# Updates of the sample states from 32 token rows each, with one block pattern of 512 columns

**Trace summary.** One profiled execution on the slowest core, in us unless ns is written; L12 is line 12 of the kernel. 1 busy time (PEld: TensorE's weight loads), 2 busy tenths in 40 slices (PEclk: granted clock), 3 DMA queues, 4 the chain that ended last, 5 costly groups with the idle time before them and its releaser, 6 DMA issues.

```text
span 2857.9 us, 57832 instructions; the slowest of 8 cores (2831.1 to 2857.9 us)
## 1 busy us (share of the span) xinstructions
PE 2609.4 (91%) x18963; PEld 1739.1 (61%) x18963; DVE 1485.4 (52%) x3262; ACT 917.9 (32%) x2487; POOL 331.1 (12%) x278
## 2 busy tenths in 40 slices
PE   5788989999989999989679799999999999999997
PEld 4577767778767777767567544544544454445543
DVE  5666776776766667668455323344234422443245
ACT  5735454565545464455321101200000000000004
POOL 3100000001100001111122100101110111101102
PEclk9999989999989999999868789999999999999999
DMA  9544243244342435554547884656744675467643
GB/s 226 130 77 73 51 74 65 61 68 77 68 67 58 66 56 62 57 68 58 132 136 206 208 153 96 94 64 76 89 52 52 74 89 65 40 74 89 74 43 135
DMA packets 517420, 250.47 MB, mean 88 GB/s; under 512 B 364649, under 2 KB 488453, under 8 KB 513418
## 3 DMA queue, kind: packets, MB, share of 16 engines
q0 software_dynamic: 307152, 105.00, 33.8%
q1 hardware_dynamic: 209838, 140.73, 19.2%
q10 hardware_dynamic: 144, 1.05, 0.1%
HBM read 302.02 MB, written 49.71 MB: 123 GB/s over the span
## 4 chain that ended last, share of the span: by engine, by line
PE 81%; DVE 7%; issue 4%; DMA 4%; ACT 3%; SPq 1%; DVEq 0%; POOL 0%; ACTq 0%; POOLq 0%
PE pb L1351 12%; PE pb L1791 12%; PE pb L1787 12%; PE pb L1800 12%; PE pb L1766 4%; PE pb L1385 4%; PE pb L1303 4%; PE pb L1293 3%; PE pb L1287 2%; DVE tmb L2342 2%; PE pb L1623 1%; PE pb L1517 1%; PE pb L1510 1%; DMA xs<-xin 1%; PE pb L1655 1%
## 5 line engine op out<-in xcount | busy, mean ns | idle before, releaser
L1351 PE MATMUL pb<-hT,w 128*128 128x348 bf16 (+1 forms) x2976 | 521.5, 321 | 34.0 <-DVE K L2345 14.2
L1351 PEld LDWEIGHTS pb<-hT,w 128*128 128x128 bf16 x2976 | 292.0, 101 | 176.5 <-issue 41.2
L2342 DVE TENSOR_TENSOR fft<-sil,pb 128x512 bf16<-128x512 f32 x132 | 73.2, 555 | 605.5 <-PE pb L1791 605.5
L1787 PE MATMUL pb<-h2t,wg 128*128 128x512 bf16 (+1 forms) x2112 | 364.7, 326 | 0.0
L1791 PE MATMUL pb<-h2t,wu 128*128 128x512 bf16 (+1 forms) x2112 | 364.7, 326 | 0.0
L2316 ACT ACTIVATE sil<-pb 128x512 f32<-128x512 f32 x132 | 64.8, 491 | 928.9 <-PE pb L1787 928.9
L1800 PE MATMUL pb<-wd,fft 128*128 128x512 bf16 x1584 | 344.0, 379 | 0.7 <-DVE x L2342 0.7
L2342 DVE TENSOR_TENSOR x<-x,pb 128x512 f32<-128x512 f32 x396 | 269.8, 687 | 70.4 <-PE pb L1800 70.1
L1787 PEld LDWEIGHTS pb<-h2t,wg 128*128 128x128 bf16 x2112 | 179.4, 98 | 168.3
L1791 PEld LDWEIGHTS pb<-h2t,wu 128*128 128x128 bf16 x2112 | 178.9, 98 | 166.1
L1800 PEld LDWEIGHTS pb<-wd,fft 128*128 128x128 bf16 x1584 | 154.5, 98 | 185.3 <-issue 1.6
(11 more groups left out here) (391 smaller groups left out, 3852.5 us busy)
## 6 DMA issues: line engine op xcount, KB each, us to landing
w<-w_in POOLq DMA_DIRECT2D x52, 512.0 KB, 7.3
wg<-w_gate POOLq DMA_DIRECT2D x44, 512.0 KB, 7.3
wu<-w_up POOLq DMA_DIRECT2D x44, 512.0 KB, 9.6
wd<-w_down POOLq DMA_DIRECT2D x11, 2048.0 KB, 21.5
xs<-xin SPq DMA_DIRECT2D x17, 1024.0 KB, 7.9
xs<-xin SPq DMA_DIRECT2D x36, 256.0 KB, 2.9
y<-yb SPq DMA_DIRECT2D x9, 1024.0 KB, 3.9
gbc<-GRd SPq DMA_DIRECT2D x32, 256.0 KB, 4.0
```

The source lines that it names most:

```text
L1351: ins = pe.matmul(b[:, 0:n + 4], W3[:, kc, :], hT3[:, kc, t0:t0 + n + 4], start=(kc == 0), stop=(kc == 15))
L1787: ins = pe.matmul(b[:, 0:n], wg[:, kc, :], H2T3[:, kc, t0:t0 + n], start=(kc == 0), stop=(kc == 15))
L2342: done(dve.tensor_tensor(out, a, b, op), *what)
```

**Starting point.**

| what | value |
|---|---|
| time, median of 3 runs | 2863.46 us (2859.87 to 2864.76) |
| the profiled execution | 2859.67 us, span of its slowest core (1) 2857.9 us |
| spans of the 8 cores | 2831.1 to 2857.9 us |
| mean granted TensorE clock of the 8 cores | 0.943 to 0.952 |
| TensorE busy | 2609.4 us, 91% of the span |
| VectorE / ScalarE / GpSimd busy | 52% / 32% / 12% |
| DMA, mean over the span | 88 GB/s |

**Reference program.**

```python
def step(S, inp):                      # gated DeltaNet, per head: S is 128 x 128 for each sequence
    u_i, w_i, qk_i, qd_i, kd_i, gl_i = inp
    v_new = u_i - jnp.einsum('bhcd,bhde->bhce', w_i, S)
    o = jnp.einsum('bhcd,bhde->bhce', qd_i, S) + jnp.einsum('bhij,bhje->bhie', qk_i, v_new)
    S = S * gl_i[..., None, None] + jnp.einsum('bhcd,bhce->bhde', kd_i, v_new)
    return S, o
...
chunk_states = jnp.einsum('nbhjs,nbhjp->nbhps', Bc * jnp.exp(a_last - Acum)[..., None], xdt)
...
def step(h, inp):                      # state-space heads: h is 64 x 128 for each sequence
    cd, st, al = inp
    y_off = jnp.einsum('bhis,bhps->bhip', cd, h)
    return h * al[..., None, None] + st, y_off
```

**Patch.** Each update matmul takes only the 32 partitions that hold the tokens of its four sequences. Inside these 32 rows the pattern of masks is the same for each group of four sequences, so one operand of 4 x 128 = 512 columns is enough, where 16 x 128 = 2048 columns were written. The pattern of four columns (`RM4`) is made at the start by three small additions on GpSimd. The planner's assumed duration of the two GpSimd steps goes from 3.6 to 1.27 us. The number of matmuls, their 512 columns, the PSUM banks and VectorE's additions stay.

```diff
-        p.add(L, ('sxz', h), 3.6, r, [(A, ('sxk', h))] + ([(P, ('su', h - 1, 3))] if h else [(P, ('y', 12, 15))]))
+        p.add(L, ('sxz', h), 1.27, r, [(A, ('sxk', h))] + ([(P, ('su', h - 1, 3))] if h else [(P, ('y', 12, 15))]))
...
-        p.add(L, ('bz', g), 3.6, r, [(A, ('sbt',)), (S, ('ssl',), 4.5)] + ([(P, ('shu', 3, 3))] if g else []))
+        p.add(L, ('bz', g), 1.27, r, [(A, ('sbt',)), (S, ('ssl',), 4.5)] + ([(P, ('shu', 3, 3))] if g else []))
...
+    RM4 = S_.take("rm4", 4)
...
-    SXZ = M.take("sxz", 2048)
+    SXZ = M.take("sxz", 512)
...
-    BZ = M.take("bz", 2048)
+    BZ = M.take("bz", 512)
...
-            put(pe.matmul(b, tl(SKT, h), tl(SXZ, s4, 512), start=True, stop=True), 'su', h, s4)
+            put(pe.matmul(b, tl(SKT, h)[32 * s4:32 * s4 + 32, :], SXZ[32 * s4:32 * s4 + 32, :], start=True, stop=True), 'su', h, s4)
...
-            put(pe.matmul(b, tl(SXW, b_), tl(BZ, s4, 512), start=True, stop=True), 'shu', b_, s4)
+            put(pe.matmul(b, tl(SXW, b_)[32 * s4:32 * s4 + 32, :], BZ[32 * s4:32 * s4 + 32, :], start=True, stop=True), 'shu', b_, s4)
...
+        pool.wait_ge(*C.at('rm'))
+        for i in range(3):
+            rm_ = RM[:, 4 * i:4 * i + 4] if i == 0 else RM4
+            done(pool.tensor_tensor(RM4, rm_, RM[:, 4 * i + 4:4 * i + 8], ALU.add), 'rm4', i)
+            pool.wait_ge(*C.at('rm4', i))
...
-        rm = RM.unsqueeze(2).to_broadcast([128, 16, 128])
+        rm = RM4.unsqueeze(2).to_broadcast([128, 4, 128])
...
-            done(pool.tensor_tensor(v3(SXZ, 16), SXK[h % 2].unsqueeze(1).to_broadcast([128, 16, 128]), rm, ALU.mult), 'sxz', h)
+            done(pool.tensor_tensor(v3(SXZ, 4), SXK[h % 2].unsqueeze(1).to_broadcast([128, 4, 128]), rm, ALU.mult), 'sxz', h)
...
-            done(pool.tensor_tensor(v3(BZ, 16), tl(SBT, g).unsqueeze(1).to_broadcast([128, 16, 128]), rm, ALU.mult), 'bz', g)
+            done(pool.tensor_tensor(v3(BZ, 4), tl(SBT, g).unsqueeze(1).to_broadcast([128, 4, 128]), rm, ALU.mult), 'bz', g)
```

**Predicted.** TensorE was taken as the bound most of the time between about 1455 and 1655 us. Terms of 2.5 and 2 to 4 us were summed as 5 to 7 us less: 2863.5 - 6.5 = 2857 us, range 2838 to 2876.

**After the run.** The edit cost 2.3% of the run time.

The changed kernel took 2928.46 us (median), the kernel before 2864.11 us; the ratio is 1.0229 (95% interval 1.0211 to 1.0247), so it is 2.3% or some 65 us slower. The profiled execution took 2927.45 us, the span of its slowest core (3) is 2925.9 us, and the mean granted clock of the cores lay between 0.914 and 0.918, where before it lay between 0.943 and 0.952.

The account below looks back on a forecast made before the run.

Parts of the forecast that it names:

- The step that failed: Update matmuls, sample-state stage: 512 columns kept, so records stay 0.59 to 0.67 us, as fewer rows do not shorten a stream.
- The other side: 100 us before 1600 us: quarter-row updates may lower TensorE's clock, 0.78 to 0.65, 20 us more, 2880 us; slower 0.24.
- The estimate of 0.9 to 1.3 us a copy: GpSimd copies at a quarter of the columns: 0.9 to 1.3 instead of 3.61 us, about 2.5 us less, ten times.
- 2.5 us for that copy: Last GpSimd copy, the only one standing on the chain with its full 3.62 us: 2.5 us less.
- some of it was to be given back: Stores and loads meeting would give back some of the 5 to 7 us gained; no size stated.
- The term for the gaps: Sample-state stage: copies that come earlier may let the planner close a few more gaps, 2 to 4 us.
- Overlap: Update and state-space matmuls on different array rows might overlap, saving no more than 15 us; given a small chance.

**Why the prediction was wrong.**

**The main cause.** The updates on 32 of the 128 rows kept TensorE's granted clock at 0.50 (1.2 GHz) through the stage of the sample states, where the kernel before had 0.77 on average. TensorE was busy for 259.5 instead of 177.0 us there and idle for 22.8 instead of 39.3 us, and the output projection started 66 us later. With all 128 rows put back in, and all else of the change kept, the kernel took 2856.27 us, 0.9965 of the kernel before (0.992 to 1.0009), and the clock from 1500 to 1600 us was 0.77 to 0.84 again on the eight cores; with 32 rows but the old order of instructions it took 1.0217 times the kernel before (1.0152 to 1.0283). So the rows are the cause, and not the order.

**The step that failed.** The forecast was 2857 us, 6.5 us less than before. It put the time of TensorE's own work in the stage at no change: it left the length of an update record as it was, 0.59 to 0.67 us, on the ground that fewer rows do not shorten a stream of columns. They do not, but they lowered the clock of the stream and of everything beside it: the median record of a DeltaNet update went to 1.06 us, and the small state-space matmuls of 8 columns, untouched by the change, from 264 to 352 ns on average. In place of no change TensorE was busy 82.6 us longer. The row of the update records before already reached up to 1.20 us, twice the shortest; a length of 0.59 to 0.67 us was that of a high clock only.

**The other side.** The strongest way to a slower kernel was said to be just this: the clock goes by what TensorE multiplies, and updates on a quarter of the rows may lower it. That came true, but it stood outside the sum, and its size was too small: a fall from 0.78 to 0.65 over 100 us, 20 us more, was assumed (the trace of before has 0.80 in these 100 us). Measured was a fall from 0.77 to 0.51 over the whole stage, and 66 us. The 2880 us given for this case lay outside the stated range of 2838 to 2876 us, and any slower outcome had a chance of only 0.24. The rows that should have moved it stood in the trace of before. From 1530 to 1540 us TensorE was busy throughout and had 0.50; updates filled 2.39 us of it. From 1510 to 1520 us it was as busy and had 1.00; updates filled 6.94 us. Between the two stand matmuls of 16 columns (start, us, what, how many records):

```profile
1523.36 3.64 PE L1623 MATMUL pb<-skq,st 128*128 128x16 f32 x32
1526.85 2.03 PE L1709 MATMUL pb<-bz,sxw 128*128 128x512 f32 x2
...
1528.89 5.14 PE L1623 MATMUL pb<-skq,st 128*128 128x16 f32 x24
```

32 of them took 3.64 us, and 5 us later 24 took 5.14 us. So in these rows of the kernel before the clock already went with the large updates and not with busy time, and the run with all rows, with 0.77 to 0.84 against 0.50, shows that their rows count.

**The clock of a busy TensorE.** In the changed kernel TensorE is busy for 100 of the 100 us from 1500 us, and its granted clock there is 0.50. The Trainium skill, "TensorE: Matmul & The Clock Gate", in "What's actually happening", says that the clock is set by how busy TensorE has been of late. By that alone the changed stage would be at 2.4 GHz; the trace has 1.2 GHz, and here the measurement decides.

**The copies.** The estimate of 0.9 to 1.3 us a copy was right, 1.04 us, and the last copy stood on the chain with 1.05 instead of 3.62 us. The two terms drawn from it, 2.5 us for that copy and 2 to 4 us for gaps that the planner would close, add up to 4.5 to 6.5 us and not to the 5 to 7 us that was written, and the forecast took the upper end although some of it was to be given back. The run with all rows took 0.35% or 10 us less than the kernel before, an interval that includes no gain; it also has the new order of instructions, so the copies' own share is not shown. The term for the gaps was too small there: TensorE's idle wait for the last load of states was 15.2 to 17.9 us on the eight cores before and 8.9 to 10.0 us in that run, some 7 us less.

**Overlap.** That neighbouring updates on different rows may run at once got a small chance and at most 15 us. It happens: four records took 2.08 us, and 3.78 us when all updates were put on the same 32 rows, a kernel that took 1.0277 times the one before instead of 1.0229. This agrees with the Trainium skill, "TensorEngine Tiling (Array Packing)", "Key Properties", which has tiles of the array work in parallel. The gain, an estimate of 14 us from these two ratios, whose intervals overlap, was of the size allowed for. About as much, an estimate of 15 us, went to alternating with matmuls on all rows: with both kernels at 1.2 GHz a round from one update to the next took 4.56 instead of 4.27 us, 0.29 us more. The same section says that a change of the tiling mode drains TensorE, which fits these 0.29 us; no run here separates it from another cause.

**What stays open.** Whether the number of rows as such lowers the clock, or the array's work in parts. It is not that neighbouring updates overlap: with all updates on the same 32 rows they did not, and the clock was 0.50 all the same. With 64 rows the changed kernel took 2932.16 us, as with 32. With 96 rows it took 2880.33 us in the new order at a lower clock than with 128 (0.63 to 0.77 from 1500 to 1600 us), but the kernel before with nothing changed except its updates cut to 96 rows lost nothing, 2871.69 against 2871.01 and 2871.23 us on the same chip. Each time with 64 or 96 rows is a single one. Whether the rows of the operand that is loaded or of the one that is streamed count was not tried either, as every run cut both.

**What to carry to other kernels.**

Before cutting the rows of a matmul because the rest are zeros, look at the granted clock of the stage: where it is already below 1.0 while TensorE is busy, the large matmuls on all rows may be what holds it up, as here, where it was 0.77 with them and 0.51 without. Their rows cost no time of their own here: the shortest record of an update was 592 ns on 128 rows and 587 ns on 32. The shorter copies and the new order were worth some 10 us in this kernel (2856 us with all rows), the lost clock some 70 (2928 us). If a shorter operand is wanted all the same, time a kernel first that has the short operand on all rows, even if its sums then take in too many tokens: it tells apart what the copy brings and what the rows cost.

**What the runs showed of the hardware.**

- TensorE busy for 100 of 100 us and at 0.50 on all eight cores, with f32 matmuls of 512 columns on 32 rows among small ones on all rows; at 0.77 to 0.84 when the updates took all rows.
- The rows matter here and not the nonzero data: on 128 rows, 32 nonzero tokens to a column had 0.77 to 0.84 and 8 had 0.76 to 0.86; on 32 rows, the same 8 had 0.50.
- Two f32 updates on different groups of 32 rows run at the same time, 2.08 us for both and 2.07 us for one at 1.2 GHz; on the same 32 or 64 rows they take 3.78 us.
- TensorE's idle wait for the last load of states was 15.2 to 17.9 us in the old order, 8.9 to 10.0 us in the new one at a clock of about 0.8, and 6.3 to 7.6 us in the new one at 0.50.
